# One program for eight cores replaced by four, each with its core's own count of past tokens and sequences

**Profiler page.** One profiled execution on the slowest core, in us unless ns is written; L12 is line 12 of the kernel. 1 busy time (PEld: TensorE's weight loads), 2 busy tenths in 40 slices (PEclk: granted clock), 3 DMA queues, 4 the chain that ended last, 5 costly groups with the idle time before them and its releaser, 6 DMA issues.

```text
span 542.0 us, 10019 instructions; the slowest of 8 cores (541.0 to 542.0 us)
## 1 busy us (share of the span) xinstructions
PE 531.0 (98%) x4050; PEld 490.4 (90%) x4050; DVE 266.2 (49%) x659; ACT 202.9 (37%) x386; POOL 53.9 (10%) x148
## 2 busy tenths in 40 slices
PE   8999999999999999999999999999999999999994
PEld 4789999987889887889988999998999999999993
DVE  0632504553106677676854316224876666510366
ACT  1652667873137364456323534003300000000265
POOL 0000000000001020000001000011233433201111
PEclk9999999999999999999999999999999999999998
DMA  8961111122335431345755546886789999898841
GB/s 212 328 210 39 40 41 39 41 79 77 103 122 173 119 107 57 101 135 169 233 195 173 195 156 199 268 267 198 228 260 276 280 297 277 259 287 268 265 163 44
DMA packets 26766, 94.51 MB, mean 174 GB/s; under 512 B 3000, under 2 KB 3912, under 8 KB 26592
## 3 DMA queue, kind: packets, MB, share of 16 engines
q1 hardware_dynamic: 26720, 93.87, 55.4%
HBM read 91.53 MB, written 2.33 MB: 173 GB/s over the span
## 4 chain that ended last, share of the span: by engine, by line
PE 92%; DVE 3%; DMA 2%; ACT 2%; issue 0%; SPq 0%; POOL 0%; ACTq 0%; DVEq 0%; POOLq 0%
PE ps L577 37%; PE ps L564 8%; PE ps L1047 8%; PE ps L565 8%; PE ps L566 8%; PE ps L695 3%; PE ps L696 3%; PE ps L697 3%; DMA x_raw_raw<-xall 2%; PE ps L791 1%; PE ps L814 1%; PE ps L950 1%; PE ps L864 1%; PE ps L758 1%; PE ps L771 1%; DVE sb L1453 1%
## 5 line engine op out<-in xcount | busy, mean ns | idle before, releaser
L577 PE MATMUL ps<-sb 128*128 128x146 f32 (+3 forms) x1696 | 218.3, 288 | 0.0
L577 PEld LDWEIGHTS ps<-sb 128*128 128x128 f32 x1696 | 213.9, 189 | 1.8 <-issue 1.2
L1453 DVE SCALAR_TENSOR_TENSOR sb<-sb 128x146 f32<-128x146 f32 (+3 forms) x178 | 59.8, 390 | 42.3 <-ACT sb L1172 39.2
L1166 ACT ACTIVATE sb<-ps 128x146 f32<-128x146 f32 (+9 forms) x103 | 37.0, 377 | 89.5 <-PE ps L566 28.6
L564 PE MATMUL ps<-xp_hi_r,ring_hi_r 128*128 128x348 f32 x180 | 58.7, 326 | 1.1 <-DVE xp_lo_r L1456 1.1
L565 PE MATMUL ps<-xp_lo_r,ring_hi_r 128*128 128x348 f32 x180 | 58.0, 322 | 0.0
L566 PE MATMUL ps<-xp_hi_r,ring_lo_r 128*128 128x348 f32 x180 | 57.9, 322 | 0.0
L1456 DVE TENSOR_TENSOR ring_lo_r<-sb,ring_hi_r 128x1024 fp32r<-128x1024 f32 (+2 forms) x32 | 37.2, 1178 | 35.5 <-ACT ring_hi_r L1166 34.0
L1047 PE MATMUL ps<-sb 128*128 128x144 f32 x352 | 43.3, 286 | 0.0
L1047 PEld LDWEIGHTS ps<-sb 128*128 128x128 f32 x352 | 43.2, 190 | 0.0
L1166 ACT ACTIVATE ring_hi_r<-sb 128x1024 fp32r<-128x1024 f32 (+2 forms) x32 | 32.5, 1021 | 21.5 <-PE ps L697 10.4
(11 more groups left out here) (220 smaller groups left out, 691.9 us busy)
## 6 DMA issues: line engine op xcount, KB each, us to landing
sb<-wts SPq DMA_DIRECT2D x151, 512.0 KB, 5.0
x_raw_raw<-xall SPq DMA_DIRECT2D x8, 521.0 KB, 11.5
sb<-xnat SPq DMA_DIRECT2D x8, 448.0 KB, 3.4
sb<-params SPq DMA_DIRECT2D x1, 1382.5 KB, 18.6
sb<-xown SPq DMA_DIRECT2D x1, 584.0 KB, 19.8
o_y<-sb SPq DMA_DIRECT2D x4, 144.0 KB
sb<-wts SPq DMA_DIRECT2D x2, 256.0 KB, 7.2
sb<-ck SPq DMA_DIRECT2D x1, 512.0 KB, 5.5
```

What stands on the lines that cost most here:

```text
L577: ins = mm(out, w[:, k0 + k, :], x[:, k, :], start=(k == 0), stop=(k == nk - 1))
L1166: return act.activation(out, in_, ACT.Copy, scale=scale)
L1453: return dve.scalar_tensor_tensor(out=out, in0=in0, scalar=scalar, in1=in1, op0=op0, op1=op1)
```

**Old kernel.**

| what | before |
|---|---|
| time, median of 3 runs | 544.93 us (544.31 to 545.1) |
| span of the profiled execution | 542.0 us (cores 541.0 to 542.0) |
| PE busy | 531.0 us, 98%, 4050 matmul instructions |
| DVE, ACT, POOL busy | 266.2, 202.9, 53.9 us |
| chain that ended last | PE 92%, DVE 3%, DMA 2%, ACT 2% |
| moved by DMA | 94.51 MB, mean 174 GB/s |
| mean granted TensorE clock of the cores | 0.995 to 0.997 |
| first projections (L564 to L566, 348 or 346 columns) | 540 matmul instructions |

**Computes.**

```python
D_MODEL = 1024; SEQ = 1024; DEC_BATCH = 8; DEC_SEQ = 16; PAST_LEN = 256; D_FF = 2816

def trunk_layer(x, p, fox_past, gla_S0, conv_prev, ...):
    qa, ka, va, fa, qb, kb, vb, rb, a1, ga, gb = jnp.split(x @ w_in, ...)
    logf = jax.nn.log_sigmoid(fa + b_fgate)
    oa = fox_mixer(qa, ka, va, logf, fox_past)        # causal softmax attention with decay, 8 heads x 64
    la = jax.nn.log_sigmoid(a1 @ w_a2 + b_a2) / GLA_TAU
    ob, S_fin = gla_mixer(qb * DK_B ** -0.5, kb, vb, la, gla_S0)   # gated linear attention, 4 heads
    ob = ob * lax.rsqrt(jnp.mean(jnp.square(ob), axis=-1, keepdims=True) + LN_EPS) * g_gla
    merged = sigmoid(ga) * (oa @ w_a_out) + sigmoid(gb) * ((ob * silu(rb)) @ w_b_out)
    x1 = layer_norm(ALPHA * x + merged @ w_o)
    up = x1 @ w_up                                    # 1024 -> 5632
    val, gate = jnp.split(causal_conv3(up, conv_prev), 2, axis=-1)
    x2 = layer_norm(ALPHA * x1 + (val * gelu(gate)) @ w_down)
    y = layer_norm(ALPHA * x2 + (p @ w_pl) * sigmoid(x2 @ w_plg))
    return y, ka, va, logf, S_fin, conv_new
```

**Patch.** A class `Form` holds all sizes that came from the core's role. Four forms are built: core 7 with 7 past tiles and no sequence (W = 130), core 6 with 6 tiles and none (W = 130), cores 2 to 5 with 5 tiles and one sequence each (W = 146), cores 0 and 1 with 1 tile and two sequences each (W = 164). The pieces of the first projections follow: 3 x 342 columns on core 7, 2 of at most 450 on core 6, 2 of 394 and 392 on cores 2 to 5, and 1 of 292 on cores 0 and 1. Three rows of the past, the first weights and the wake are issued before the core's number is looked at; the rest of the program stands in four copies behind nested `If`. Steps for a sequence are looped over the form's count, and the halo keeps its own steps. The diff is cut to its core.

```diff
-NP = SEQ - OWN
-W = DEC_T + HALO + OWN
-THIRDS = ((0, 348), (348, 696), (696, XC))
...
+class Form:
+
+
+    def __init__(self, tiles, samples):
+        self.NPT, self.S = tiles, samples
+        self.NP = tiles * P
+        self.TILES = tiles + 1
+        small = max(GROUP * samples, HALO)
+        self.W = W = small + OWN
...
+        self.XC = XC = self.NP + W
+        parts = -(-XC // 512)
+        step = 2 * -(-XC // (2 * parts))
+        self.THIRDS = [(c, min(c + step, XC)) for c in range(0, XC, step)]
+        self.XB, self.WU = W + 1, HALO + W
+        past = list(range(tiles - 1))
+        groups = -(-len(past) // 3)
+        size = -(-len(past) // groups) if groups else 1
+        self.FOX_TILES = [past[c:c + size] for c in range(0, len(past), size)]
...
+LAST, FEW, MID, FIRST = Form(7, 0), Form(6, 0), Form(5, 1), Form(1, 2)
+FORM = [FIRST, FIRST, MID, MID, MID, MID, FEW, LAST]
+SAMPLES = [(0, 6), (1, 7), (2,), (3,), (4,), (5,), (), ()]
+MOST_S = max(f.S for f in FORM)
+MOST_W = max(f.W for f in FORM)
+MOST_WC = max(f.WC for f in FORM)
+MOST_XC = max(f.XC for f in FORM)
+MOST_NP = max(f.NP for f in FORM)
+MOST_C = max(f.C_ALL for f in FORM)
...
+M_ALL = 53200
+SLOTS, HI_SLOTS, EARLY = 5, 3, 3
+RING = (MOST_C + 7) // 8 * 8 + HI_SLOTS * D
+KP = RING + SLOTS * D
+X_PITCH = (MOST_XC + 7) // 8 * 8
...
-                o = [take(pe, kind, j, g) for g in range(3)]
+                o = [take(pe, kind, j, g) for g in range(PARTS)]
...
-            def load_first(i, c0, c1):
-                sp.dma_start(ring[:, i // 2, c0:c1], wts[i // 2][:, c0:c1]).then_inc(s_w0[i], 16)
-
-            for k in range(KT):
-                sp.dma_start(xpr[k], xall[:, k, :]).then_inc(s_xi[k], 16)
-                if k < 2:
-                    load_first(k, k * D // 2, (k + 1) * D // 2)
-                if k == 3:
-                    load_first(2, 0, D)
-                if k == 2:
-                    sp.dma_start(wfat, wfa).then_inc(s_wfa, 16)
+            sp.dma_start(wfat, wfa).then_inc(s_wfa, 16)
+            for k in range(EARLY, KT):
+                sp.dma_start(xpr[k], xall[:, k, 0:XC]).then_inc(s_xi[k], 16)
+                if k == EARLY:
+                    sp.dma_start(ring[:, 1, :], wts[1]).then_inc(s_w0[2], 16)
             load(2)
-            sp.dma_start(par, params).then_inc(s_par, 16)
-            sp.dma_start(brow[0:H_A, 0:NP], padm).then_inc(s_fin, 16)
-            sp.dma_start(clft[0:H_A, :], clf).then_inc(s_fin, 16)
+            sp.dma_start(par, params[:, 0:C_ALL]).then_inc(s_par, 16)
+            sp.dma_start(brow[0:H_A, 0:NP], padm[:, 0:NP]).then_inc(s_fin, 16)
+            for q in range(S):
+                sp.dma_start(clft[q][0:H_A, :], clf[q]).then_inc(s_fin, 16)
             for n in range(3, SLOTS):
                 load(n)
-            sp.dma_start(xo, xown).then_inc(s_xoi, 16)
+            sp.dma_start(xo_flat, xown[:, 0:KT * W]).then_inc(s_xoi, 16)
...
+def begin(nc, sem, sb, ps, x_early, wts, xall):
+
+    warm = sb[:, KP + EARLY * X_PITCH:KP + EARLY * X_PITCH + 512]
+    s_ones = sem("ones_ready")
+
+    def load_row(sp, k):
+        row = x_early[:, k * X_PITCH:k * X_PITCH + MOST_XC]
+        sp.dma_start(row, xall[:, k, :]).then_inc(sem(f"x_past_in{k}"), 16)
+
+    def load_half(sp, i):
+        c0 = RING + i * D // 2
+        sp.dma_start(sb[:, c0:c0 + D // 2], wts[0][:, i * D // 2:(i + 1) * D // 2]).then_inc(sem(f"first_weights_in{i}"), 16)
+
+    def sync(sp):
+        load_row(sp, 0)
+        load_half(sp, 0)
+        load_row(sp, 1)
+        load_half(sp, 1)
+        load_row(sp, 2)
+
+    def vector(dve):
+        dve.memset(warm, 1.0).then_inc(s_ones, 1)
+
+    def tensor(pe):
+        pe.wait_ge(s_ones, 1)
+        for _ in range(WAKE):
+            pe.matmul(ps[:, 7, :], warm[:, 0:P], warm, start=True, stop=True)
+
+    sync(nc.sync)
+    vector(nc.vector)
+    tensor(nc.tensor)
+
+
+def launch(nc, *args):
+
+    with ExitStack() as ctx:
+        base = (nc.sbuf_base + 31) // 32 * 32
+        sb = ctx.enter_context(nc.sbuf_tensor("sb", [P, M_ALL], F32))
+        ps = ctx.enter_context(nc.psum_tensor("ps", [P, 8, 512], F32))
+        x_early = nc.alloc_sbuf_tensor_at("x_early", [P, EARLY * X_PITCH], F32, offset=base + 4 * KP)[:, :]
+        made = {}
+
+        def sem(name):
+            if name not in made:
+                made[name] = ctx.enter_context(nc.semaphore(name))
+            return made[name]
+
+        begin(nc, sem, sb, ps, x_early, args[0], args[3])
+        core = nc.partition_id()
+        with nc.If(core >= 6):
+            with nc.If(core >= 7):
+                build(nc, LAST, "last_", sem, base, sb, ps, x_early, *args)
+            with nc.Else():
+                build(nc, FEW, "few_", sem, base, sb, ps, x_early, *args)
+        with nc.Else():
+            with nc.If(core >= 2):
+                build(nc, MID, "mid_", sem, base, sb, ps, x_early, *args)
+            with nc.Else():
+                build(nc, FIRST, "first_", sem, base, sb, ps, x_early, *args)
```

More of the change, by code:

```diff
@@ L114, with cols @@
 DN_END = [DN_ORDER.index((o, NC_FF - 1)) // KT for o in range(KT)]
+NKB, NK, NV = 0, 4, 8
+class Form:
[5 more added lines that the diff above has]
+        self.W = W = small + OWN
+        self.MA, self.HM = slice(small, W), slice(W - QF, W)
+        self.SA = [slice(GROUP * i, GROUP * i + DEC_T) for i in range(samples)]
+        self.HAS = [slice(a.stop, a.stop + HALO) for a in self.SA] or [slice(0, HALO)]
+        self.HA = self.HAS[-1]
+        self.NGR = len(self.HAS)
+        self.SH = GROUP if samples else HALO
+        self.G0 = [GROUP * i for i in range(self.NGR)]
+        self.WC = WC = DEC_T * samples + OWN
+        self.PIECES = [(slice(DEC_T * i, DEC_T * (i + 1)), a) for i, a in enumerate(self.SA)]
+        self.PIECES.append((slice(DEC_T * samples, WC), self.MA))
+        self.SEGS = self.SA + [self.MA] + self.HAS
+        self.XC = XC = self.NP + W
[7 more added lines that the diff above has]
+        self.FOX_TILES = [past[c:c + size] for c in range(0, len(past), size)]
+        self.FOX_TILES.append([tiles - 1, tiles])
+        self.VG = -(-self.TILES // 4)
+        self.NQA = NV + 4 * self.VG
+        self.NQB = self.NQA + 4
+        self.NG = self.NQB + 4
+        self.NVB = self.NG + 8
+        self.NRB = self.NVB + 8
+        self.NGA, self.NGB = self.NRB + 8, self.NRB + 16
+        self.NAO = self.NGB + 8
+        self.NBO = self.NAO + 4
+        self.NWO = self.NBO + 8
+        self.NUP = self.NWO + 8
+        self.NDN = self.NUP + 2 * NC_FF
+        self.NPL = self.NDN + NC_FF
+        self.NPG = self.NPL + 2
+        self.CHUNKS = self.NPG + KT
+        self.C_ALL = 0
+        def cols(n):
+            self.C_ALL += n
+            return self.C_ALL - n
+        self.C_ID = cols(P)
+        self.C_ONE = cols(P)
+        self.C_LEV = cols(7 * HB)
+        self.C_LEVS = cols(5 * self.SH)
+        self.C_HALO = cols(1)
+        self.C_MASKM = cols(QF)
+        self.C_MASKS = cols(DEC_T)
+        self.C_SPREAD = cols(P)
+        self.C_SCAN = cols(H_B * W)
+        self.C_EPS = cols(1)
+        self.C_UM = cols(W)
+        self.C_BFG = cols(1)
+        self.C_BA2 = cols(H_B)
+        self.C_GGLA = cols(KT)
+        self.C_LN = cols(6 * KT)
+        self.C_CW = cols(4 * 2 * NC_FF)
+        self.C_CACHE = cols(samples * 2 * 2 * NC_FF)
+        self.C_WA2 = cols(H_B * DK)
+        self.C_SUM4 = cols(P)
@@ L140, in shape_constants @@
[L140 to L143, removed]
+        c[g + DT, f.C_LEVS + 4 * SH - 1] = 1.0
+        c[g:g + SH, f.C_LEVS + 4 * SH:f.C_LEVS + 5 * SH] = np.eye(SH)
+        c[g + DT:g + SH, f.C_HALO] = 1.0
+    c[:, f.C_MASKM + HALO:f.C_MASKM + QF] = np.where(s > t, NEG, 0.0)
+    c[:, f.C_MASKM:f.C_MASKM + HALO] = NEG
+    c[:, f.C_MASKS:f.C_MASKS + DEC_T] = np.where(t > s % DEC_T, NEG, 0.0)[:, :DEC_T]
@@ L149, in shape_constants @@
-    c[:, C_UM:C_UM + W] = 1.0
-    c[:, C_UM + HA.start:C_UM + HA.stop] = float(core > 0)
-    return c
-def build(nc, wts, wfa, xnat, xall, xown, pown, params, padm, clf, ck, cv, s0,
-          o_y, o_k, o_v, o_vs, o_f, o_st, o_ss, o_cv):
+            c[g * FA + H_A:g * FA + H_A + RANK, f.C_SUM4 + row:f.C_SUM4 + row + RANK] = np.eye(RANK)
+    c[:, f.C_UM:f.C_UM + W] = 1.0
+    for a in f.HAS:
+        c[:, f.C_UM + a.start:f.C_UM + a.stop] = float(core > 0 and a == f.HA)
+    return c
+M_ALL = 53200
@@ L207, in build @@
[L207 to L215, removed]
@@ new lines, in build @@
+        ln_end = place(off["sc"], ("z1", KT * W), ("c1", KT * W), ("q1", KT * W), ("x1", KT * W), ("g1", KT * XB))
+        e2 = max(e2, ln_end)
+        place(off["z1"], ("g2", KT * XB))
+        if not two:
+            place(off["rms"], ("pS", S * 3 * P))
+        e3 = place(e2, ("zp", H_B * NP), ("kbp", H_B * NP), ("tmp", 2 * NP), ("vgs", S * 256))
+        assert off["ring"] == RING and off["kp"] == KP
+        if e3 + 5 * up8(XC) + KT * FA + 16 <= M_ALL:
+            place(e3, ("x_raw1", 3 * XC), ("x_raw2", 2 * XC), ("wfa", KT * FA))
```

(154 more changed lines are left out.)

666 lines of the change are left out of this document (341 added, 325 removed).

**Predicted.** TensorE was taken to bound the kernel, core 7 ending last: 545 - 22 (owned columns) - 1.5 (first projections) - 5 (sequence's matmuls) - 1 (last layer norm) + 2 (jump) = about 517 us, range 507 to 528.

**Effect.** Slower: a run takes 2.7% more time than it did.

The changed kernel takes 559.31 us (median of 6 runs, 557.88 to 562.19) against 545.01 us before (544.31 to 545.31): a ratio of 1.0273, with a 95% interval of 1.0246 to 1.0301. It is slower by 14.3 us.

The account below looks back on a forecast made before the run.

Parts of the forecast that it names:

- The bottleneck and the core that ends last: Whole kernel: TensorE bounds it, busy 98% of the span; core 7 ends last, cores 2 to 5 near 500 us.
- 130 columns in place of 146 save 21 to 23 us: Core 7's owned columns: about 2050 instructions fall from 124.5 ns to 113 to 114 ns each, saving 21 to 23 us.
- the sequence's own matmuls: Core 7 loses its sequence, so that sequence's small matmuls go, some 5 us together.
- First projections 1 to 2 us: First projections on core 7: 342 columns in place of 348 save 1 to 2 us over 540 instructions.
- The jump costs 1 to 3 us: Reading the core's number and jumping adds 1 to 3 us, mostly behind the first transfers.
- The transfers "just keep up" with the faster matmuls: Weight phase: transfers move 288 GB/s; 16 instructions per 512 KB at 113 ns want 290, so they just keep up.
- The way to the other side: Weight stream: cores out of step could disturb it down to 245 GB/s, ending near 550 us; slower had chance 0.05.
- the end, up to the last store: Last layer norm on core 7: it shrinks by about 1 us.

**Why the prediction was wrong.**

**What made the kernel slower.** The main cause is one store. The output of the new convolution state was made 6 values wide so that four programs can share it, of which six of the eight cores fill only 2 or 4; their store became 5632 pieces of 8 or 16 bytes in place of 128 stretches of 704 bytes. Around such a store the weight transfers hardly move (on core 7, 42 and 14 GB/s in the two worst stretches of 14 us, instead of some 300). TensorE then runs dry for 39.5 us on core 7. Its clock falls to the lower level (0.50 granted) while it idles, and the first matmuls behind a hole still run at it, so it is also busy 502.8 us instead of 495.4. With that store alone made whole again the changed kernel takes 514.71 us instead of 559.31; with that store alone cut up, the kernel before takes 583.79 us instead of 544.74.

**The bottleneck and the core that ends last: right.** TensorE was to bound the kernel and core 7 to be the last; with the store whole core 7 ends at 513.0 us, 97% of it busy on TensorE. Cores 2 to 5 were put near 500 us and end at 501.4 to 504.4.

**130 columns in place of 146 save 21 to 23 us: right, a little small.** A matmul was to fall from 124.5 to 113 or 114 ns, not to the 111 that columns alone would give. Measured with the store whole: 201 at 131 columns from 414.84 to 437.52 us (113 ns each) and 352 at 128 columns from there to 476.82 us (112 ns each). Over some 2050 instructions that is 23 to 25 us. From its first plain f32 matmul on owned columns to the start of the down projection core 7 took 307.8 us before (157.1 to 464.9) and 282.8 us with the store whole (154.7 to 437.5), which also holds the sequence's own matmuls; the down projection itself went from 43.0 to 39.2 us. Together that is 28.8 us, where 22 for the columns and 5 for the sequence's matmuls were put down.

**First projections 1 to 2 us: right.** On core 7 the three-part matmuls ran from 14.7 to 109.8 us before and from 15.6 to 108.9 us after, 1.8 us less.

**The jump costs 1 to 3 us: too small.** Its start was sized rightly: the first transfer behind the pick is issued at 8.68 us on core 7, where core 3 before issued its sixth at 3.44, and core 7's first useful matmul comes at 8.9 us instead of 6.7, of which 0.9 us are left when the split matmuls begin. What was not thought of is the way out. On core 7 of the kernel before the span ends 1.9 us after the last store was issued (539.45 to 541.3 us); with four programs and the store whole it ends 6.3 us after it (506.69 to 513.0 us). So the two ends cost 0.9 and 4.4 us, 5.3 where 2 were put down. The other cores of that run tell where it comes from. On cores 0 and 1, whose copy of the program is built last, the span ends 2.0 us after the last store's issue, about as before; on the other six it ends 5.6 to 6.3 us after it. At the start the first transfer behind the pick is issued at 8.7 us on core 7, 9.7 on core 6, 12.0 to 13.3 on cores 2 to 5, and 14.3 and 16.2 on cores 0 and 1, in the order in which the copies are built. That the engines spend this time jumping over the other copies is an inference from this order; no run moves a copy. The Trainium skill says in "Runtime: NRT & Kernel Launch", section "Instruction fetch mechanics", that a taken branch whose target is not in the current window of pages has to fetch that page before execution goes on. The waits at both ends would fit it, but no run here shows the fetch.

**The transfers "just keep up" with the faster matmuls: the step that failed.** Only the loads were looked at; what the stores do to them was put at nothing, without a reason. 304 GB/s were moved at 113 ns a matmul, so the loads do keep up where no such store is near; but the same queue carries the stores, and one of them had changed its shape. The change said so in two lines, the output's new width (6 values a row in place of 4) and the slice that is stored. The page before shows nothing of it, since this store of 88 KB is not among the issues that it lists; the number to work out was pieces, not bytes. What was put at nothing cost 44.6 us.

**The way to the other side: the right place, the wrong reason.** The weight stream was named as what could make the kernel slower, by cores out of step that bring it down to 245 GB/s, at 550 us. The sum behind that figure was wrong too: 128 chunks at 274 us, where the forecast had 128 x 16 x 113 ns = 231, add 43 us to 517, which makes 560. That this lies next to the measured 559.31 is luck, for it is not what happened. With the store whole the cores end 38 us apart and TensorE waits for no weights. The coupling that there is acts between two cores: with small pieces on core 6 alone, core 7 ends at 531.9 us instead of 513.0, and the other six end where they did, within the spread of their runs (504.4 us at most, where with all stores whole it was up to 506.0). Core 7 has no small piece of its own there, but its 4096-byte load packets take 1.24 us on average while it is held up, instead of 0.20. The Trainium skill says in "HBM Reference" (its opening and "Specifications (TRN2)") that two NeuronCores share one HBM domain and its bandwidth; these traces agree in that core 6's store holds up core 7 and no third core. In "DMA: Bandwidth & Descriptors", section "Specifications", the Trainium skill gives at least 512 bytes as what full rate needs and says that below it the engine reads, modifies and writes. The runs agree in that pieces of 8 and 16 bytes cost much (39.1 us for 16 bytes on every core); that the engine reads and modifies, they don't show. They also show that being under 512 bytes is not all, since 128 stretches of 352 bytes on core 7 cost nothing that can be seen.

The sum without the missed term was 517 us; the run that takes the missed term away gave 514.71. That is closer than its terms: core 7's span fell by 28.3 us (541.3 to 513.0), and of this the owned columns and the sequence gave 28.8 us and the first projections 1.8. The stretch between these two gave 1.5 that nobody had put down, and the end, up to the last store, 1.5 where 1 was put down. The copies took back 5.3 us where 2 were put down. The errors partly cancel.

**What to carry to other kernels.**

When outputs are widened or padded so that several programs can share them, look at every store whose last dimensions are then sliced: the transfer falls apart into as many pieces as there are rows in all partitions. Here 5632 pieces of 16 bytes (88 KB) on each core cost 39 us in a kernel that uses up 512 KB of weights in 2 us (16 matmuls at 124.5 ns). Pad at the end of a partition's stretch, not inside it, and let the host take it apart. In a profile, a DMA share near or over 1 with GB/s near zero was the sign (1.76 with 31 GB/s, then 0.90 with 6); look for the last store issued ahead of it, on the core itself and on its neighbour.

**What the runs showed of the hardware.**

- A store in small pieces stops the loads issued behind it: on core 7 the GB/s fell from about 300 to 6 and the share rose to 1.76. From its issue at 463.8 us to the next matmul, which waited for weights until 493.1 us, 29 us passed. Its 5632 packets start within 17.7 us of these; over 16 DMA engines that is, by estimate, 50 ns a piece and engine. In the rest the loads' 4096-byte packets were slow, 2.9 us on average instead of 0.20.
- It also holds up one other core: core 7 lost 18.9 us to a store of 44 KB by core 6, which lost 23.2 us itself; the other six lost nothing.
- 5632 pieces of 16 bytes on every core cost 20.7 us when they start 64 bytes apart in memory, 39.1 us when 24 bytes apart, and 34.1 us when side by side in memory but apart in SBUF.
- An f32 matmul instruction of 128 to 131 columns comes every 112 to 113 ns, of 147 columns every 124.5 ns: 16 columns fewer saved 11 to 12 ns, where 16/147 of 124.5 would be 13.6.
- With four copies of the program behind nested branches, the first transfer behind the pick came at 8.7 us on the core of the first copy and at 14.3 and 16.2 us on those of the last; the span ended 2.0 us after the last store on the cores of the last copy and 5.6 to 6.3 us after it on all others.
